# Gelu and gate product one step later in a hybrid decoder trunk, with other places for the exponential visits, the GLU and the attention pairs

## The edit

Four things are done. In the MLP, the gelu of up tile `j` and its product with the gate tile move from step `j` to step `j + 1`. In ScalarE's program the exponential groups become `visit(n, s)`, called right behind `mix(n, s)` and ahead of the delayed gelu. In the mixer, `GLU` moves from step 12 to 11, its evaluation and the sums of squares one or so steps earlier, and the second attention pair and all of the output projection one step later. In the prologue, the first x block is loaded in four pieces, the second x block has a tile of its own (`x3f`) and is loaded and normalised earlier, and the order of blocks is another. Some weight loads of GpSimd's queue and some layer setup steps are moved by a step or two.

```diff
+    x3f = at_("x3f", [128, 8, 512], F32, interm0)
...
-    ff_act = Steps(sem("ff_act"), [(s, j) for j in UPS for s in ('a', 'cy', 'gelu')])
+    ff_act = Steps(sem("ff_act"), [x for j in range(NJ + 1) for x in ([('gelu', j - 1)] if j else []) + ([('a', j), ('cy', j)] if j < NJ else [])])
...
# TensorE's program, mix(n, s)
             elif s == 11:
                 dve(n, 'g1')
                 proj(n, 'g3', M0)
+                act(n, 'yb')
+                dve(n, 'y1')
+                for kk in range(2):
+                    if kk == 1:
+                        act(n, 'kt')
+                    for k in range(2):
+                        ins = mm(B(M3 - kk), wglu[:, k, kk * 128:(kk + 1) * 128], y2b[:, k, :], k == 0, k == 1)
+                    mx_pe.did(ins, n, 'glu%d' % kk)
...
-            elif s in (16, 19):
-                p = (s - 16) // 3
+            elif s in (16, 20):
+                p = (s - 16) // 4
...
-            elif s == 18:
+            elif s == 19:
                 act(n, ('R', 1, 7))
                 dve(n, ('f', 0, 1))
                 pv_inter(n, 1, 0)
                 pv_inter(n, 1, 1)
-            elif s == 21:
+            elif s == 22:
                 dve(n, ('fm', 1, 1))
                 oproj(n, 0)
                 oproj(n, 1)
-            elif 22 <= s <= 25:
-                i = s - 22
+            elif 23 <= s <= 26:
+                i = s - 23
...
# ScalarE's program
+        def visit(n, s):
+            l = n // 4
+            if s == 4:
+                exp_set()
...
+                for p in range(2):
+                    pe(n, 'gk%d' % p)
+                    mx_act.did(act(U(n, p, p + 1)[:, 0, :], B(M2 + p), AF.Exp, scale=-1.0, bias=pcol(l, PP_BGK + p)), n, 'e%d' % p)
+                own(n, 'e1')
+                mx_act.did(act(U(n, 0, 2), U(n, 0, 2), AF.Ln, bias=1.0), n, 'l')
+                gelu_set()
...
+        def gelu(t, j):
+            e.wait_ge(ff_dve.h, ff_dve.at(t, ('s0', j)))
+            ff_act.did(act(fcv[j % 3][:], fcv[j % 3][:], AF.Gelu_apprx_tanh), t, ('gelu', j))
...
-                if n < NB:
+                if n < NB and s != NJ:
                     mix(n, s)
+                    visit(n, s)
+                if t >= 0 and 1 <= s <= NJ:
+                    gelu(t, s - 1)
+                if n < NB and s == NJ:
+                    mix(n, s)
+                if t >= 0 and s < NJ:
+                    affine(t, s)
                 if s == 1 and t >= 0:
                     n1_rstd(t - 1)
...
-                if t >= 0 and s < NJ:
-                    e.wait_ge(ff_dve.h, ff_dve.at(t, ('s0', s)))
-                    ff_act.did(act(fcv[s % 3][:], fcv[s % 3][:], AF.Gelu_apprx_tanh), t, ('gelu', s))
...
# VectorE's program
+        def gated(t, j):
+            if j == 14:
+                e.wait_ge(hs_l.h, hs_l.after(min(t + 3, 15)))
+            e.wait_ge(ff_act.h, ff_act.at(t, ('gelu', j)))
+            e.wait_ge(ff_pe.h, ff_pe.at(t, ('g', j)))
+            ff_dve.did(tt_(interm[:, j, :], fcv[j % 3][:], B(gbank(j)), ALU.mult), t, ('tt', j))
...
             for s in range(NQ):
-                if t >= 0 and s in (1, 2):
-                    n1_apply(t - 1, 4 * s - 4, 4 * s)
-                if n < NB:
+                late = t >= 0 and s in (17, 21)
+                if s == NJ and t >= 0:
+                    gated(t, NJ - 1)
+                if n < NB and not late:
                     mix(n, s)
+                if t >= 0 and s in (2, 3):
+                    n1_apply(t - 1, *((0, 5), (5, 8))[s - 2])
+                if t >= 0 and 1 <= s < NJ:
+                    gated(t, s - 1)
                 if t >= 0 and s < NJ:
...
                     up_conv(t, s)
+                if n < NB and late:
+                    mix(n, s)
...
# SyncE's program: prologue loads
-            if i > 0:
-                e.wait_ge(pn_dve.h, pn_dve.end(i - 1))
-            move(px_l, XB[1][:], x_d[(0, 1, 3, 2)[i]])
+            if i == 0:
+                for q in H4:
+                    move(pq_l[q], XB[1][:, 2 * q:2 * q + 2, :], x_d[0][:, 2 * q:2 * q + 2, :])
+            else:
+                move(px_l[i], x3f[:] if i == 1 else XB[1][:], x_d[(0, 3, 1, 2)[i]])
```

More of the change, by code:

```diff
@@ L244, in build_program @@
     ff_pe = Steps(sem("ff_pe"), [(s, j) for j in UPS for s in 'ug'] + [('d', i) for i in K8])
-    ff_act = Steps(sem("ff_act"), [(s, j) for j in UPS for s in ('a', 'cy', 'gelu')])
-    ff_dve = Steps(sem("ff_dve"), [('co', i) for i in H4] + [(s, j) for j in UPS for s in ('s1', 'cr', 's0', 'tt')]
+    ff_act = Steps(sem("ff_act"), [x for j in range(NJ + 1) for x in ([('gelu', j - 1)] if j else []) + ([('a', j), ('cy', j)] if j < NJ else [])])
+    ff_dve = Steps(sem("ff_dve"), [('co', i) for i in H4] + [x for j in range(NJ + 1) for x in ([('tt', j - 1)] if j else []) + ([('s1', j), ('cr', j), ('s0', j)] if j < NJ else [])]
                    + [('add', i) for i in K8])
@@ L257, in build_program @@
     mx_act = Steps(sem("mx_act"), [
-        'gkl', 'u0', 'u1', 'rx0', 'rx1', 'e0', 'e1', 'l', 'rg0', 'rg1', 'xb0', ('tr', 0), ('ti', 0), 'v0', 'v1', 'xb1', 'v2',
+        'gkl', 'u0', 'u1', 'rx0', 'rx1', 'rg0', 'rg1', 'xb0', 'e0', 'e1', 'l', 'v0', ('tr', 0), ('ti', 0), 'v1', 'xb1', 'v2',
         'eq', 'ek', 'x0', 'x1', ('tr', 1), ('ti', 1), 'v3', 'a0', 'a1', 'a2', 'lq', 'xq', 'tg0',
-        'gy', 'yb', 'kt', 'tg1', 'tg2', 'tg3', 'sqr', 'tl0', 'tl1', *[('R', 0, n) for n in H4], *[('R', 0, n) for n in range(4, 8)], 'sqs',
-        'ln', 'ex', ('so', 0), *[('R', 1, n) for n in K8],
+        'gy', 'yb', 'kt', 'tg1', 'tg2', 'tg3', 'tl0', 'tl1', 'sqr', 'sqs', *[('R', 0, n) for n in H4], 'ln', 'ex',
+        *[('R', 0, n) for n in range(4, 8)], ('so', 0), *[('R', 1, n) for n in K8],
         ('gln', 0), ('gex', 0), ('so', 1), ('gln', 1), ('gex', 1),
@@ L266, in build_program @@
         *[('i', i) for i in range(6)], 'ic', 'q0', 'ss', 'm1', 'q1', 'k0', *[('o', i) for i in K8], 'k1', 'g0', 'm2',
-        'y0', 'y1', 'h0', 'h1', 'hl', 'g1', 'g2', 'rm', 'g3',
-        *[x for hf in range(2) for x in [('m', 0, hf, 0), ('m', 0, hf, 1), *[('P', 0, 4 * hf + i) for i in H4]] + ([('S', 0)] if hf else ['gl'])],
+        'y0', 'y1', 'h0', 'h1', 'hl', 'g1', 'g2', 'rm', 'g3', 'gl',
+        *[x for hf in range(2) for x in [('m', 0, hf, 0), ('m', 0, hf, 1), *[('P', 0, 4 * hf + i) for i in H4]] + ([('S', 0)] if hf else [])],
         *[x for hf in range(2) for x in [('m', 1, hf, 0), ('m', 1, hf, 1), *[('P', 1, 4 * hf + i) for i in H4]]
@@ L273, in build_program @@
     ly_dve = Steps(sem("ly_dve"), ['s5', 'S', 'hl'])
-    cst_l, cb_l, pp_l, lam_l, bc_l, lw_l, px_l, hs_l, us_l, u4_l, am_l, x_l, xst_l, out_l = [Loads(sem(n)) for n in (
-        "cst_l", "cb_l", "pp_l", "lam_l", "bc_l", "lw_l", "px_l", "hs_l", "us_l", "u4_l", "am_l", "x_l", "xst_l", "out_l")]
+    cst_l, cb_l, pp_l, lam_l, bc_l, lw_l, hs_l, us_l, u4_l, am_l, x_l, xst_l, out_l = [Loads(sem(n)) for n in (
+        "cst_l", "cb_l", "pp_l", "lam_l", "bc_l", "lw_l", "hs_l", "us_l", "u4_l", "am_l", "x_l", "xst_l", "out_l")]
+    px_l = [Loads(sem("px_l%d" % i)) for i in range(4)]
+    pq_l = [Loads(sem("pq_l%d" % i)) for i in range(4)]
     rn_l = [Loads(sem("rn_l%d" % i)) for i in range(3)]
@@ L480, in mix @@
                 proj(n, 'g3', M0)
-            elif s == 12:
[L482 to L489, removed]
+                act(n, 'yb')
[6 more added lines that the diff above has]
+                    mx_pe.did(ins, n, 'glu%d' % kk)
+            elif s == 12:
+                act(n, 'tl1')
                 scores(n, 0, 0)
             elif s == 13:
-                dve(n, ('P', 0, 3))
-                scores(n, 0, 1)
-            elif s == 14:
                 act(n, 'sqs')
+                dve(n, 'g3')
                 for nm, b, q in (('nr', M0, 0), ('ns', M1, 2)):
@@ L499, in mix @@
                     mx_pe.did(ins, n, nm)
+                dve(n, ('P', 0, 3))
+                scores(n, 0, 1)
+            elif s == 14:
                 dve(n, ('P', 0, 7))
@@ L608, in tensor_program @@
                             setup((n + 1) // 4, w)
-                    if t < 0 and s in (10, 16):
-                        pnorm((s - 4) // 6)
+                    if t < 0 and s in (3, 16):
+                        pnorm(1 if s == 3 else 2)
                 elif t > 0 and s == 0:
@@ L674, in mix @@
                 evict(n, 'rx1', rx[:, 1, 3:515], M0)
[L675 to L687, removed]
             elif s == 4:
@@ L711, in mix @@
                 evict(n, 'v3', vtok[:, 3, :], M0)
[L712 to L723, removed]
             elif s == 9:
@@ L736, in mix @@
                 gate_tanh(n, 3)
+                for kk in range(2):
+                    pe(n, 'glu%d' % kk)
+                    mx_act.did(act(U(n, 4 + kk, 5 + kk)[:, 0, :], B(M3 - kk), AF.Tanh, scale=0.5, bias=pcol(l, PP_BGLU + kk)), n, 'tl%d' % kk)
                 dve(n, 'rm')
@@ L739, in mix @@
             elif s == 13:
[L740 to L745, removed]
                 dve(n, 'gl')
```

(154 more changed lines are left out.)

56 lines of the change are left out of this document (17 added, 39 removed), and 2 rows, old and new, of the table mx_pe.

## The computation

```python
for l in range(4):
    h = rmsnorm(x, attn_norm[l])
    q, k, v, g, gk_low, s5_u, rg_x, rg_gate = split(h @ w_in[l])
    y_gla = gla_mixer(...)      # chunked gated linear attention: exp of cumulated log gates,
                                # scores and states by 64-row chunks, rmsnorm, times silu(g)
    y_s5 = rmsnorm(s5_mixer(...), s5_norm[l])      # gelu(y), then y * sigmoid(y @ w_glu + b_glu)
    y_rg = rmsnorm(rglru_mixer(...), rg_norm[l])   # causal conv, exp/sqrt gates, scan, gelu gate
    x = x + concatenate([y_gla, y_s5, y_rg], -1) @ w_out[l]
    h = rmsnorm(x, mlp_norm[l])
    up, gv = split(h @ w_up[l])                    # 2 x 2816 columns
    up = causal_dwconv(up, conv_w, conv_b)         # width 3
    x = x + (gelu(up) * gv) @ w_down[l]
return rmsnorm(x, final_norm)
```

## The kernel as it stood

| what | before |
|---|---|
| median of 3 runs | 3587.41 us (3585.22 to 3591.68) |
| profiled execution, its own time | 3596.91 us |
| its span (core 2, the slowest of 8; 3574.2 to 3595.1) | 3595.1 us |
| mean granted TensorE clock, median of die 0 / die 1 | 0.940 / 0.942 |
| TensorE matmul busy | 3028.4 us (84%) |
| weight load busy | 1358.6 us (38%) |
| VectorE busy | 2058.5 us (57%) |
| ScalarE busy | 1733.0 us (48%), of it 274 table loads of 1283 ns |
| DMA | 507.31 MB, mean 141 GB/s |

### Its profile

One profiled execution on the slowest core, in us unless ns is written; L12 is line 12 of the kernel. 1 busy time (PEld: TensorE's weight loads), 2 busy tenths in 40 slices (PEclk: granted clock), 3 DMA queues, 4 the chain that ended last, 5 costly groups with the idle time before them and its releaser, 6 DMA issues.

```text
span 3595.1 us, 51757 instructions; the slowest of 8 cores (3574.2 to 3595.1 us)
## 1 busy us (share of the span) xinstructions
PE 3028.4 (84%) x16973; PEld 1358.6 (38%) x17280; DVE 2058.5 (57%) x3498; ACT 1733.0 (48%) x2697; POOL 508.2 (14%) x928
## 2 busy tenths in 40 slices
PE   5488988989888897988879798897888878898897
PEld 2133433434334343433434344333433333343343
DVE  7456364665646556467564646556675563746543
ACT  5555353554535545355553535445454553544532
POOL 2011111111111111111111111110211111111110
PEclk7698999999999999999999999998999999999999
DMA  6676988769777786976869787886878878677777
GB/s 122 137 132 120 167 138 145 133 119 172 131 147 132 146 166 125 171 141 128 151 122 182 131 150 134 148 157 127 151 129 158 155 127 163 124 132 129 129 139 134
DMA packets 186434, 507.31 MB, mean 141 GB/s; under 512 B 52480, under 2 KB 57664, under 8 KB 179264
## 3 DMA queue, kind: packets, MB, share of 16 engines
q0 software_dynamic: 131312, 387.21, 67.2%
q1 hardware_dynamic: 54864, 116.78, 10.2%
HBM read 837.59 MB, written 53.48 MB: 248 GB/s over the span
## 4 chain that ended last, share of the span: by engine, by line
PE 36%; DVE 19%; ACT 17%; DMA 13%; issue 12%; SPq 2%; DVEq 1%; ACTq 0%; POOL 0%; POOLq 0%
PE ps L307 35%; DVE fcv L905 8%; DMA ring<-w_down 6%; ACT fcv L620 4%; ACT rstd L620 4%; ACT L635 3%; DMA ring<-w_up 3%; SPq L1404 2%; ACT XB L620 2%; ACT L632 1%; DMA u<-us 1%; DVE interm L905 1%; ACT Rb L620 1%; DVE XB L908 1%; DVE XB L905 1%
## 5 line engine op out<-in xcount | busy, mean ns | idle before, releaser
L307 PE MATMUL ps<-Af,ring 128*128 128x512 bf16 x5449 | 1305.1, 393 | 136.8 <-DMA ring<-w_up 59.4
L307 PEld LDWEIGHTS ps<-Af,ring 128*128 128x128 bf16 x5632 | 553.9, 101 | 826.7 <-issue 246.6
L307 PE MATMUL ps<-Am,mring 128*128 128x512 bf16 x2776 | 650.8, 385 | 46.7 <-DVE Am L897 19.8
L905 DVE SCALAR_TENSOR_TENSOR fcv<-ps,pp,fcv 128x511 f32<-128x511 f32 x704 | 524.1, 744 | 288.9 <-ACT cyb L876 287.7
L307 PE MATMUL ps<-interm,ring 128*128 128x512 bf16 x2756 | 640.3, 385 | 54.0 <-DMA ring<-w_down 46.1
L620 ACT ACTIVATE fcv<-fcv 128x512 f32<-128x512 f32 x355 | 223.5, 629 | 889.0 <-DVE fcv L905 888.8
L897 DVE TENSOR_TENSOR XB<-XB,ps 128x1024 f32<-128x1024 f32 (+1 forms) x192 | 165.6, 864 | 534.6 <-PE ps L307 531.9
L620 ACT ACTIVATE SQ<-XB 128x512 bf16<-128x512 f32 (+1 forms) x200 | 147.8, 762 | 653.2 <-DVE XB L897 599.4
L307 PEld LDWEIGHTS ps<-interm,ring 128*128 128x128 bf16 x2816 | 277.5, 99 | 398.1 <-issue 80.7
L307 PEld LDWEIGHTS ps<-Am,mring 128*128 128x128 bf16 x2816 | 273.6, 99 | 399.0 <-issue 102.9
L897 DVE TENSOR_TENSOR interm<-fcv,ps 128x512 bf16<-128x512 f32 x352 | 242.1, 688 | 315.0 <-ACT fcv L620 276.9
(11 more groups left out here) (202 smaller groups left out, 2561.8 us busy)
## 6 DMA issues: line engine op xcount, KB each, us to landing
ring<-w_up POOLq DMA_DIRECT2D x352, 512.0 KB, 7.8
ring<-w_down POOLq DMA_DIRECT2D x128, 704.0 KB, 9.2
mring<-w_in POOLq DMA_DIRECT2D x288, 256.0 KB, 8.8
mring<-w_out POOLq DMA_DIRECT2D x128, 256.0 KB, 7.8
xs<-XB SPq DMA_DIRECT2D x48, 512.0 KB, 8.8
XB<-xs SPq DMA_DIRECT2D x12, 2048.0 KB, 11.9
XB<-x SPq DMA_DIRECT2D x8, 2048.0 KB, 12.8
hm<-interm SPq DMA_DIRECT2D x15, 1024.0 KB, 10.2
```

What stands on the lines that cost most here:

```text
L307: return e.matmul(out, lhsT=lhsT, rhs=rhs, start=start, stop=stop, skip_group_check=True, **kw)
L905: return e.scalar_tensor_tensor(out=out, in0=in0, scalar=scalar, in1=in1, op0=op0, op1=op1)
```

## Measured

Faster: a run takes 6.7% less time than it did.

The changed kernel takes 3346.51 us (median of 4 runs) against 3589.55 us of the kernel before, measured beside it. The ratio is 0.9326, with a 95% interval of 0.9302 to 0.9351: 6.7% faster, some 240 us. The forecast was 3500 us with a range of 3435 to 3565, so the direction was right and the size was not: the gain is more than twice the 87 us that were forecast. (Ratios leave out runs in which one die of the chip ran at a lower clock; the medians include them.)

What follows compares the result with a forecast made beforehand. The prediction took TensorE to set the pace, 84% busy with some 567 us idle. It summed 3587 - 90 (passes) + 15 (shorter lead) - 13 (prologue) to about 3499 us, and predicted 3500 us, range 3435 to 3565.

Steps and rivals of the forecast that it cites:

- The gain per pass: Interleaved MLP and mixer passes: 2.7 us S5 gap, 2 us late up tile, 1.3 us other pair waits; 6 us, 15 passes, 90 us.
- The gap ahead of the S5 output: TensorE's 5.44 us gap before the S5 output should fall by about half, 2.7 us a pass.
- A gap of 3.27 us before a late up tile: TensorE's gap and the slow 15 matmuls after it should mostly go, as the second pair gets a step more; 2 us.
- The wait for the states: TensorE's gap ahead of the row-sum after the states, 77.3 us, 19.6 in the prologue; 1.3 us for the pair's remaining waits.
- The weight waits I leave as they are: Waits for weights, 59.4 us in sum, taken as unchanged, so no gain.
- The charge for the shorter lead: TensorE's next up tile waits for a product behind the previous step's visit; a cost of 1 us a pass, 15 us.
- The prologue: Early load of a block into its own tile removes ScalarE's 14.37 us wait for x; 13 us gain with the norm moved.

## Afterwards

### Why the prediction was wrong

**The main cause.** The gelu and product one step later are what makes the change fast. Taken out of the changed kernel alone, its time went from 0.9326 to 1.0378 of the kernel before; put into the kernel before alone, it gave 0.9705. It ends the wait in which ScalarE stood for VectorE's convolution within the same step: 888.8 us before, 198.9 us with the delay alone, 206.6 us with the whole change, 959.0 us with all but the delay. With it goes TensorE's wait ahead of the S5 output: 76.6 us before, 1.1 with the delay alone, 0.2 with the whole change, 78.9 with all but the delay. The prediction named this mechanism and the direction. It failed on its size, on where one gap comes from, and on what comes on top.

**The gain per pass (6 us forecast, 16.8 measured).** This is the term that was mis-sized. The prediction looked at three gaps and let them fall in part. The sum of TensorE's idle in a pass was 28.8 us, and it fell to 14.9. Four things were wrong in it.

- The gap ahead of the S5 output was to fall by half, by 2.7 us. It went wholly, 5.1 us a pass. ScalarE's stand of 4.13 us ahead of the visit and VectorE's stand of 4.46 us behind it were both in the chain, and both fell.
- A gap of 3.27 us before a late up tile, with the slow matmuls behind it, was to go because the second attention pair gets a step more (2 us forecast). It did not go, and it had another cause: the visit for the norm of the first attention pair in step 17, which stands where it stood. Ahead of that tile TensorE waited 2.5 us a pass for the product; now it waits 3.2 us a pass ahead of this tile and the one before it. ScalarE of the kernel before, then of the changed one, at this visit:

```profile
1638.70 1.06 ACT L620 ACTIVATE rstd<-rstd 128x1024 f32<-128x1024 f32 x1
1639.77 1.28 ACT L632 ACT_TABLE_LOAD   x1
1641.07 0.78 ACT L620 ACTIVATE fcv<-ps,pp 128x512 f32<-128x512 f32 x1
...
1644.21 0.63 ACT L620 ACTIVATE fcv<-fcv 128x512 f32<-128x512 f32 x1 [2.32 <-DVE fcv L905]
```

```profile
1510.38 1.28 ACT L637 ACT_TABLE_LOAD   x1
1511.67 0.63 ACT L625 ACTIVATE fcv<-fcv 128x512 f32<-128x512 f32 x1
```

- Many gaps were not counted, or not in full. Up to the S5 output TensorE's idle fell by 7.5 us a pass (9.0 to 1.5), of which the S5 gap is 5.1; a wait ahead of the v projection, 42.5 us in sum, was gone too. From there to the first down tile the prediction had 3.3 us, the clock among it; the idle fell by 7.6 us (15.7 to 8.1). The wait for the states, 3.9 us a pass, was given to the extra step of the second pair, but it was gone with the delay alone, where the pair stood in its old place, and it was 72.7 us in sum with all but the delay, where the pair had its extra step (77.3 before). With only the second pair and the output projection put back a step in the changed kernel, the ratio was 0.9391 against 0.9326, with overlapping intervals.
- Of the clock it priced one gap, the one that stayed. Matmuls behind the gaps that went gained 2.9 us a pass beyond the idle time: the eight `KT` matmuls took 1.14 instead of 2.08 us, at a granted clock of 1.00 (2.4 GHz) instead of 0.50 (1.2 GHz). Over the whole kernel the granted clock was 0.960 on the median core of die 0 instead of 0.940. The Trainium skill, "TensorE: Matmul & The Clock Gate", section "Wait — 56ns, not 53.3ns?", says that back-to-back matmuls start N / 1.2 GHz apart cold and about N / 2.4 GHz apart warm. The eight `KT` matmuls have 2304 columns, which makes 1.92 and 0.96 us by that rule, and the trace agrees with both within 0.2 us.

**"The weight waits I leave as they are".** This step failed outright. The changed places of the weight loads in GpSimd's queue were in the change, and the gap was in the old trace, at up tile 13, behind a load of output weights that waited for TensorE:

```profile
1606.84 1.70 PE L307 MATMUL ps<-Af,ring 128*128 128x512 bf16 x4 [4.64 <-DMA ring<-w_up]
```

With only those loads put back into the changed kernel it took 0.9609 of before instead of 0.9326, some 100 us, and the wait for up weights rose from 20.8 to 78.2 us. Put into the kernel before alone, they gave 0.997, which is no clear difference. So a reader of the old trace would have been right to give them nothing by themselves; what was missed is that they gain their worth once the delay has removed the longer wait: 1.8% on top of the delay (with intervals that overlap a little), 3.0% in the whole change.

**The charge for the shorter lead (1 us a pass).** The prediction held that TensorE's next up tile would wait for a product that stands behind the visit. In steps 0 to 8, where three of the mixer's visits are, TensorE's idle fell to 1.5 us a pass: the up and mixer matmuls of the step cover the visit. But the wait for the product did rise in sum, from 47.1 to 133.4 us, and to 156.8 us with the delay alone. Of the 8.7 us a pass in the changed kernel 5.9 us stand ahead of up tiles 14 to 19, where a step holds few mixer matmuls, and 2.0 us ahead of down tiles. The rows of the changed kernel show it, TensorE and then VectorE:

```profile
1507.18 3.61 PE L310 MATMUL ps<-Af,ring 128*128 128x512 bf16 x16 [0.94 <-DVE interm L919]
1513.42 8.65 PE L310 MATMUL ps<-Af,ring 128*128 128x512 bf16 x32 [2.62 <-DVE interm L919]
```

```profile
1512.47 0.69 DVE L919 TENSOR_TENSOR interm<-fcv,ps 128x512 bf16<-128x512 f32 x1 [3.91 <-ACT fcv L625]
```

VectorE waits 3.91 us for a gelu that stands behind the visit of step 17, and TensorE waits 2.62 us for VectorE. The charge was of the right kind and too small: 1 us a pass against a rise of 5.8. It did not decide the outcome, since other waits fell further. Whether a larger lead would take these 133 us away was not tried.

**The prologue (13 us forecast, 5.1 measured).** ScalarE's wait of 14.37 us for the load of an x block did go, but a shorter one took its place: it now waits 8.15 us for the store of the block normalised just before, because it writes its squares into the tile that is being stored. TensorE's gap at that place fell from 19.56 to 10.63 us. ScalarE of the kernel after:

```profile
132.36 4.26 ACT L625 ACTIVATE Af<-XB 128x512 bf16<-128x512 f32 x8 [8.15 <-DMA hm<-Af]
```

Some of that gain was given back earlier in the prologue: TensorE waits 5.36 us for the v eviction at 67.48 us, where it waited 2.15 before, and its first `KT` matmul starts at 93.50 instead of 89.92 us. The first x block in four pieces brought nothing: TensorE's first matmul starts at 19.52 us, and at 19.51 before.

**What stays open.** The delay and the loads together reach 0.9529, the change 0.9326. Two waits make up 4.3 of the 4.8 us of idle time a pass between them: for the S5 input `u` (31.9 us in sum, 1.1 in the change), whose loads the change puts ahead of a 1 MB store in SyncE's queue and which then land after 5.9 instead of 12.0 us, and for the states (51.0 us, of them 19.2 in the prologue, and 2.1). Neither the order in SyncE's queue nor the visits and the GLU were moved alone, so the cause of this last part is read from traces and not shown by a run.

### What to carry to other kernels

When engines work fixed programs step by step, look for an engine that does A, waits for another engine's B, and then does C in the same step. Put C into the next step: everything queued behind the wait, here the visits, then starts earlier. Do not price it by the length of the wait: 690 us less of it brought some 105 us with the delay alone. What counts is what the wait passes on to the engine that sets the pace. Then look again at what was in the shade of that wait: a load order worth nothing before was worth 1.8 to 3% afterwards, and a layout made for the pipelined order was 3.8% slower without it. And price such a change by TensorE's whole idle time per stage, not by the two or three longest gaps, and follow each gap back to the instruction that makes it before you credit a part of the change with it. The Trainium skill, "Perfetto Trace Analysis", section "Optimizing Scalar/DVE Operations", says that breaking up instructions may let work be completed sooner where Scalar and Vector aren't saturated but cause bubbles on other engines. Here they were at 48 and 57% and cost TensorE such bubbles; no instruction was broken up, and putting the same instructions in another order took TensorE's idle time of a pass from 28.8 to 14.9 us.

### What the runs showed of the hardware

A gap on TensorE can cost more than its own length. After 5.51 us of idle, 16 matmuls of 128x512 took 5.71 us instead of 3.61 us, 2.1 us more, at a granted clock of 0.61; after 5.44 us, eight smaller ones took 2.08 instead of 1.14 us, at 0.50. After the gap of 2.62 us in the changed kernel, 32 matmuls took 8.65 us at 0.81, where 32 in a warm stretch took 7.07 us at 1.00. But not each gap has this price: in the kernel before, TensorE stood for 3.83 us until 1633.01, the granted clock stayed at 1.00, and the next 16 matmuls of this size took 3.62 us.

The eight 32 KB loads of `u` landed after 13.6, 11.6 and 12.0 us (medians) in three kernels that had the 1 MB store ahead of them in the same queue (before, delay alone, delay and loads), and after 5.9 and 6.4 us in two that had it behind them (the changed kernel, and the same with its weight loads put back). No run changed this order alone.
